# Weight units of a DMA-fed hybrid block kernel: issued by GpSimd's queue instead of SyncE's

## The chip, the cores and the metric

The kernel runs on 8 cores of one Trainium2 chip. All cores run the same program on inputs of their own and exchange nothing. The metric is the device time in microseconds (us) of the slowest core.

## The reference, cut to what matters

One layer of an encoder block is computed for x of shape (1, 256, 2048) in float32. All weight matrices are float32, and every element of them is read once by each core that needs it.

```python
h = _rmsnorm(x, norm_w)
u = einsum('bsd,dn->bsn', h, w_in)            # 2048 x 14848: q, k, v, gates of both branches
aq, ak, av, az, rq, rk, rv, rz, ga, gr = _split_cols(u)
o_a = _window_attention(aq, ak, av, ...)      # chunks of 64 tokens, a window of two chunks
o_r = _retention(rq, rk, rv, gn_w)            # chunkwise retention over all earlier chunks
y_a = (o_a * silu(az)) @ w_br_attn
y_r = (o_r * silu(rz)) @ w_br_ret
x = x + (sigmoid(ga) * y_a + sigmoid(gr) * y_r) @ w_out
```

## The kernel before, in words

Core c computes the output rows of chunk c // 2 (64 tokens). Two cores share a chunk; each reads a differently ordered stream of the weights and writes one half of the output columns.

The weights come as one list of 156 units of 1 MiB each (128 partitions of 8 KiB), named UNITS and numbered u = 0 to 155 here. The text calls them unit 0, unit 1 and so on, so the ninth unit is unit 8. There are 12 "deep" units (k, v and the retention's k, for all tokens; ScalarE and VectorE first split them into a high and a low part, w_hi and w_lo) and 144 "wide" units, which TensorE multiplies as they are. Units 0 to 147 are read from the tensor `stream`, units 148 to 155 from `w_out`. The last unit, 155, is named LAST.

All units go through one ring in the on-chip memory, `w_raw`, with RING = 8 slots; unit u lies in slot u % 8. The order in which units are loaded is the order in which TensorE uses them. In the kernel before SyncE's queue (SP) issues all loads, in order, through the function `load_unit`. For each unit it waits for two things:

- that the slot is free: the work on unit u - 8 is done. For a wide unit TensorE counts `wide_done`; for a deep unit VectorE counts `deep_lo` (L313 and the lines before it).
- that unit u - 3 has landed (IN_FLIGHT = 3), on the semaphore `raw_loaded` of its slot (L310). So at most three units are under way.

The semaphore wait and the issue of a unit together show under L310 and L313 in the trace; the last unit is cut into four pieces of 256 KiB (L318), each with a semaphore of its own, so that TensorE can begin on the first of them.

SP also issues the loads of x, of the tables and of `decay_s` (128 KiB, needed by the retention at unit RET_SCORES_AT, issued in the list of units behind unit Q_T_AT), and at the end the two stores of the output (L337).

GpSimd's queue (POOL) does nearly nothing: it waits for `rstd_ready`, which VectorE raises, and then issues two tiny DMAs (L345) that copy 64 values of `rstd_x` into each half of `rstd_own`.

Of the kernel before, what the change touches and what calls it, by code (L numbers as in the profile page):

```python
# [65 lines left out]
OUT_PARTS, OUT_KT, OUT_NB = 2, 4, NB // 2  # L66
# [5 lines left out]
UNITS = [("deep", n) for n in range(DEEP_UNITS)] + [("wide", n) for n in range(_FIRST_WIDE)]  # L72
# [4 lines left out]
OUT_UNITS = STEPS  # L77
RING = 8
IN_FLIGHT = 3
W_SLOTS = 2  # L80
UNIT_ELEMS = DEEP_KT * NB
# [41 lines left out]
def hybrid_block_kernel(nc, x, stream, w_out, vectors, tables, decay, out):  # L123
# [33 lines left out]
    LAST = len(UNITS) - 1  # L157
# [6 lines left out]
    with ExitStack() as ctx:  # L164
# [8 lines left out]
        def sb(name, shape, offset, dt=F32):  # L173
            size = 4
            for n in shape[1:]:
                size *= n
            return nc.alloc_sbuf_tensor_at(name, shape, dt, offset=offset), offset + (size + 31) // 32 * 32
# [6 lines left out]
        w_raw, _ = sb("w_raw", [P, RING, UNIT_ELEMS], r_ring)  # L184
# [76 lines left out]
        def sem(name):  # L261
            return ctx.enter_context(nc.semaphore(name))


        raw_loaded = [sem(f"raw_loaded{s}") for s in range(RING)]
        wide_done, wide_free = sem("wide_done"), [sem("wide_free0"), sem("wide_free1")]
        deep_hi, deep_lo, deep_done, deep_free = sem("deep_hi"), sem("deep_lo"), sem("deep_done"), sem("deep_free")

        x_loaded = [sem(f"x_loaded{n}") for n in range(3)]
        last_loaded, decay_loaded = [sem(f"last_loaded{k}") for k in range(OUT_KT)], sem("decay_loaded")  # L270
# [24 lines left out]

        block = ctx.enter_context(nc.Block())

        @block.sync
        def _(sp):
            def load_unit(u):  # L300

                if u >= RING:
                    kind, n = UNITS[u - RING]
                    if kind == "wide":
                        sp.wait_ge(wide_done, n + 1)
                    else:
                        sp.wait_ge(deep_lo, 2 * (n + 1))
                if u >= IN_FLIGHT:
                    landed = u - IN_FLIGHT
                    sp.wait_ge(raw_loaded[landed % RING], 16 * (landed // RING + 1))  # L310
                src = stream[u] if u < len(UNITS) - OUT_UNITS else w_out[u - (len(UNITS) - OUT_UNITS)]
                if u < LAST:
                    sp.dma_start(w_raw[:, u % RING, :], src).then_inc(raw_loaded[u % RING], 16)  # L313
                    return

                for k in range(OUT_KT):
                    part = slice(k * UNIT_ELEMS // OUT_KT, (k + 1) * UNIT_ELEMS // OUT_KT)
                    sp.dma_start(w_raw[:, u % RING, part], src[:, part]).then_inc(last_loaded[k], 16)  # L318


            halves = [slice(n * HALF, (n + 1) * HALF) for n in range(2)]
            sp.dma_start(x_s[:, 1, halves[0]], x[P:SEQ, halves[0]]).then_inc(x_loaded[0], 16)
            sp.dma_start(tab[:, :], tables).then_inc(tab_loaded, 16)
            sp.dma_start(vec[:, :], vectors).then_inc(vec_loaded, 16)
            sp.dma_start(x_s[:, 1, halves[1]], x[P:SEQ, halves[1]]).then_inc(x_loaded[1], 16)
            for u in range(DEEP_UNITS):
                load_unit(u)
            sp.dma_start(x_s[:, 0, :], x[0:P, :]).then_inc(x_loaded[2], 16)
            for u in range(DEEP_UNITS, len(UNITS)):
                load_unit(u)  # L330
                if u == Q_T_AT:
                    sp.dma_start(decay_s[OWN, :], decay).then_inc(decay_loaded, 16)

            for part in range(OUT_PARTS):
                cols = slice(part * OUT_NB, (part + 1) * OUT_NB)
                sp.wait_ge(out_ready, part + 1)
                sp.dma_start(out[:, cols], out_s[:, cols]).then_inc(out_stored, 16)  # L337
            sp.wait_ge(out_stored, 16 * OUT_PARTS)

        @block.gpsimd  # L340
        def _(pool):

            pool.wait_ge(rstd_ready, 1)
            for half in range(2):
                pool.dma_start(rstd_own[half * CHUNK:(half + 1) * CHUNK, :], rstd_x[OWN, 1:2]).then_inc(own_loaded, 16)  # L345

        @block.scalar
        def _(act):
            def split_hi(n):

                u = UNITS.index(("deep", n))
                act.wait_ge(raw_loaded[u % RING], 16 * (u // RING + 1))
                for e in range(2):
                    s = 2 * n + e
                    if s >= W_SLOTS:
                        act.wait_ge(deep_done, s - W_SLOTS + 1)
                    nc.scalar.activation(w_hi[:, s % W_SLOTS].rearrange("p k n -> p (k n)"),  # L357
                                         w_raw[:, u % RING, e * WIDE_KT * NB:(e + 1) * WIDE_KT * NB],
                                         ACT.Copy).then_inc(deep_hi, 1)
# [382 lines left out]
        def _(pe):  # L742
# [48 lines left out]
            def wide_products(u, n):  # L791
                pair, c = n // STEPS, n % STEPS
                if c == 0:
                    claim(pair)
                if n == 0:
                    pe.wait_ge(h_ready, 4)
                if n == W_RV[0] * STEPS:
                    for s in uT_ready:
                        pe.wait_ge(s, KT // 2)
                if n == W_BRA[0] * STEPS:  # L800
                    pe.wait_ge(gaT_ready, 2)
                if pair == W_BRR[0] and c % 4 == 0:

                    pe.wait_ge(grT_ready, c // 4 + 1)
                pe.wait_ge(raw_loaded[u % RING], 16 * (u // RING + 1))
                w = w_raw[:, u % RING, :].rearrange("p (k a n) -> p k a n", k=WIDE_KT, a=2)
                acc = wide_acc[pair % 2]
                for k in range(WIDE_KT):
                    kt = c + STEPS * k
                    first, last = kt == 0, kt == KT - 1  # L810
                    if pair in W_RV:

                        for i in range(2):
                            cols = slice(i * RET_V, (i + 1) * RET_V)
                            for a in range(2):
                                h = a * RET_PAIRS + 2 * W_RV.index(pair) + i
                                ins = nc.tensor.matmul(acc[a * CHUNK:(a + 1) * CHUNK, cols],  # L817
                                                       uT[:, kt, h * CHUNK:(h + 1) * CHUNK], w[:, k, a, cols],
                                                       start=(first and i == 0), stop=(last and i == 1))
                        continue  # L820
                    for a in range(2):
                        ins = nc.tensor.matmul(acc[a * CHUNK:(a + 1) * CHUNK, :], own_cols(pair, kt), w[:, k, a, :],  # L822
                                               start=first, stop=last)
                ins.then_inc(wide_done, 1)

            def out_products(u, n):
                part, c = n // OUT_STEPS, n % OUT_STEPS
                acc = wide_acc[(W_OUT + part) % 2]
                if c == 0:
                    claim(W_OUT + part)  # L830

                    pe.wait_ge(res_ready, 1)
                    for a in range(2):
                        nc.tensor.matmul(acc[a * CHUNK:(a + 1) * CHUNK, 0:OUT_NB], tab[OWN, OWN],
                                         res[OWN, a, part * OUT_NB:(part + 1) * OUT_NB], start=True, stop=False)
                if part == 0:

                    pe.wait_ge(mT_ready, 2 * c // OUT_STEPS + 1)
                if u < LAST:
                    pe.wait_ge(raw_loaded[u % RING], 16 * (u // RING + 1))  # L840
                w = w_raw[:, u % RING, :].rearrange("p (k a n) -> p k a n", k=OUT_KT, a=2)
                for k in range(OUT_KT):
                    if u == LAST:
                        pe.wait_ge(last_loaded[k], 16)
                    kt = 2 * c + k % 2 + STEPS * (k // 2)
                    for a in range(2):
                        ins = nc.tensor.matmul(acc[a * CHUNK:(a + 1) * CHUNK, 0:OUT_NB],  # L847
                                               own_cols(W_OUT, kt), w[:, k, a, :],
                                               start=False, stop=(kt == KT - 1))
                ins.then_inc(wide_done, 1)  # L850
# [220 lines left out]
```

## Time and the profile before

| what | value |
|---|---|
| device time, median of 3 runs | 503.63 us (502.23 to 503.73) |
| device time of the profiled execution | 503.78 us |
| span of its slowest core, core 2 | 502.0 us |
| spans of the other cores | 496.5 to 500.9 us |
| TensorE, busy share of the span | 79% |
| VectorE, ScalarE, GpSimd, busy share | 19%, 14%, 0% |
| read from HBM by one core | 165.98 MB |

The span runs from the first to the last instruction of a core. The device time is 1.8 us longer than it in this execution. A busy share is an average over the whole span. The profile was taken on core 2; where a row is of another core, its group says so.

### The profile page before, as it was taken

How to read it: one execution, taken by the hardware profiler on the slowest of the kernel's cores; microseconds unless marked ns; L12 is line 12 of the kernel's file. 1: busy time of each engine (PE TensorE's matmuls, PEld its weight loads, DVE VectorE, ACT ScalarE, POOL GpSimd, SP SyncE). 2: the span in 40 equal slices, each digit the busy share in tenths (PEclk: the TensorE clock that was granted, in tenths of full speed). 3: DMA queues.
4: the chain of work that ended last, by engine and by line, in shares of the span. 5: the costliest groups of instructions: out<-in, count | busy, mean ns of one | idle time of the engine just before them, and what ended most of it. 6: DMA issues, size and time to landing. Idle time of an engine off the chain costs nothing.

```text
span 502.0 us, 4632 instructions; the slowest of 8 cores (496.5 to 502.0 us)
## 1 busy us (share of the span) xinstructions
PE 396.6 (79%) x1952; PEld 182.6 (36%) x1952; DVE 97.0 (19%) x176; ACT 71.9 (14%) x116; POOL 1.4 (0%) x6
## 2 busy tenths in 40 slices
PE   3589778899968977696959999998876676756676
PEld 2353242554515342342515534333323343212143
DVE  1654413442013110101004401011010021210100
ACT  1641210452021210101013211000010000000000
POOL 0000000000000000000000000000000000000000
PEclk9989989899997999898998999999999999999998
DMA  8999999999999999999999999999999999999995
GB/s 199 336 345 338 340 346 338 329 332 337 349 339 349 341 321 345 336 343 337 347 345 322 337 336 348 344 345 347 324 338 339 341 345 341 349 333 334 337 338 181
DMA packets 24068, 166.54 MB, mean 332 GB/s; under 512 B 2864, under 2 KB 3248, under 8 KB 4080
## 3 DMA queue, kind: packets, MB, share of 16 engines
q1 hardware_dynamic: 23984, 166.25, 98.1%
q8 instruction: 15, 0.25, 0.2%
q14 instruction: 5, 0.04, 0.0%
q0 software_dynamic: 64, 0.00, 0.0%
HBM read 165.98 MB, written 0.26 MB: 331 GB/s over the span
## 4 chain that ended last, share of the span: by engine, by line
DMA 84%; PE 13%; DVE 1%; SPq 1%; issue 1%; ACT 0%
DMA w_raw<-stream 81%; PE wide_acc L822 6%; DMA w_raw<-w_out 4%; PE wide_acc L847 1%; PE deep_acc L774 1%; PE deep_acc L776 1%; PE deep_acc L775 1%; PE deep_acc L940 1%; PE mis L926 1%; PE deep_acc L941 1%; PE deep_acc L942 1%; DVE w_lo L486 0%; ACT w_hi L357 0%; PE mis L744 0%; SPq L310 0%
## 5 line engine op out<-in xcount | busy, mean ns | idle before, releaser
L822 PE MATMUL wide_acc<-w_raw,hT_own 128*64 128x512 f32 x704 | 164.0, 605 | 16.8 <-DMA w_raw<-stream 16.8
L822 PEld LDWEIGHTS wide_acc<-w_raw,hT_own 128*64 128x64 f32 x704 | 46.3, 137 | 113.8 <-issue 80.6
L774 PE MATMUL deep_acc<-w_hi,hT_hi 128*128 128x512 f32 x80 | 38.7, 484 | 28.5 <-DVE w_lo L486 28.5
L486 DVE TENSOR_TENSOR w_lo<-w_raw,w_hi 128x1024 fp32r<-128x1024 f32 x24 | 28.5, 1222 | 125.4 <-ACT w_hi L357 125.3
L822 PE MATMUL wide_acc<-w_raw,grT 128*64 128x512 f32 x128 | 31.0, 604 | 18.0 <-DMA w_raw<-stream 17.9
L817 PE MATMUL wide_acc<-w_raw,uT 128*64 128x256 f32 x256 | 31.2, 385 | 17.5 <-DMA w_raw<-stream 17.5
L776 PE MATMUL deep_acc<-w_hi,hT_lo 128*128 128x512 f32 x80 | 36.9, 461 | 0.0
L775 PE MATMUL deep_acc<-w_lo,hT_hi 128*128 128x512 f32 x80 | 36.8, 460 | 0.0
L822 PE MATMUL wide_acc<-w_raw,gaT 128*64 128x512 f32 x128 | 31.0, 605 | 6.6 <-DMA w_raw<-stream 6.6
L357 ACT ACTIVATE w_hi<-w_raw 128x1024 fp32r<-128x1024 f32 x24 | 24.2, 1048 | 69.6 <-DMA w_raw<-stream 65.4
L774 PEld LDWEIGHTS deep_acc<-w_hi,hT_hi 128*128 128x128 f32 x80 | 18.4, 230 | 41.4 <-DVE w_lo L486 19.8
L817 PEld LDWEIGHTS wide_acc<-w_raw,uT 128*64 128x64 f32 x256 | 17.4, 136 | 31.5 <-DMA w_raw<-stream 21.4
L822 PEld LDWEIGHTS wide_acc<-w_raw,grT 128*64 128x64 f32 x128 | 8.0, 136 | 39.2 <-DMA w_raw<-stream 24.9
L847 PE MATMUL wide_acc<-w_raw,mT 128*64 128x256 f32 x128 | 16.8, 415 | 5.6 <-DMA w_raw<-w_out 5.6
L776 PEld LDWEIGHTS deep_acc<-w_hi,hT_lo 128*128 128x128 f32 x80 | 18.4, 230 | 4.7
L775 PEld LDWEIGHTS deep_acc<-w_lo,hT_hi 128*128 128x128 f32 x80 | 18.6, 233 | 4.0
L680 DVE TENSOR_SCALAR uT<-deep_acc,vec 128x512 f32<-128x512 f32 x8 | 6.0, 751 | 69.5 <-PE deep_acc L942 69.5
L822 PEld LDWEIGHTS wide_acc<-w_raw,gaT 128*64 128x64 f32 x128 | 7.8, 136 | 25.8 <-DMA w_raw<-stream 15.2
L847 PEld LDWEIGHTS wide_acc<-w_raw,mT 128*64 128x64 f32 x128 | 10.2, 147 | 12.0 <-issue 4.6
L940 PE MATMUL deep_acc<-aT_hi,x_hi 128*128 128x512 f32 x32 | 14.3, 447 | 0.0
L466 ACT ACTIVATE uT<-deep_acc,vec 128x512 f32<-128x512 f32 x8 | 5.5, 688 | 59.0 <-PE deep_acc L942 59.0
L744 PE MATMUL mis<-tab,x_s 128*128 128x128 f32 x32 | 6.6, 357 | 8.3 <-DMA tab<-tables 6.1
(126 smaller groups left out, 198.4 us busy)
## 6 DMA issues: line engine op xcount, KB each, us to landing
w_raw<-stream SPq DMA_DIRECT2D x148, 1024.0 KB, 9.2
w_raw<-w_out SPq DMA_DIRECT2D x7, 1024.0 KB, 9.5
x_s<-x SPq DMA_DIRECT2D x2, 512.0 KB, 6.0
x_s<-x SPq DMA_DIRECT2D x1, 1024.0 KB, 12.1
w_raw<-w_out SPq DMA_DIRECT2D x4, 256.0 KB, 7.4
out<-out_s SPq DMA_DIRECT2D x2, 128.0 KB, 4.1
tab<-tables SPq DMA_DIRECT2D x1, 146.0 KB, 4.9
decay_s<-decay SPq DMA_DIRECT2D x1, 128.0 KB, 9.9
```

Of the source, the lines that this page charges most:

```text
L357: nc.scalar.activation(w_hi[:, s % W_SLOTS].rearrange("p k n -> p (k n)"), w_raw[:, u % RING, e * WIDE_KT * NB:(e + 1) * WIDE_KT * NB], AC ...
L466: nc.scalar.activation(uT[:, c, :], deep_acc[0][:, :], ACT.Copy, scale=vec[:, V_NORM + c:V_NORM + c + 1]).then_inc(uT_ready[0], 1)
L486: nc.vector.tensor_tensor(w_lo[:, s % W_SLOTS].rearrange("p k n -> p (k n)"), w_raw[:, u % RING, e * WIDE_KT * NB:(e + 1) * WIDE_KT * NB], ...
L680: nc.vector.tensor_scalar(uT[:, c, :], deep_acc[1][:, :], vec[:, V_NORM + c:V_NORM + c + 1], None, ALU.mult).then_inc(uT_ready[1], 1)
L744: return nc.tensor.transpose(dst, src, ident)
L774: nc.tensor.matmul(dst, hT_hi[:, kt, toks], hi, start=(kt == 0), stop=False)
L775: nc.tensor.matmul(dst, hT_hi[:, kt, toks], lo, start=False, stop=False)
L776: ins = nc.tensor.matmul(dst, hT_lo[:, kt, toks], hi, start=False, stop=(kt == KT - 1))
L817: ins = nc.tensor.matmul(acc[a * CHUNK:(a + 1) * CHUNK, cols], uT[:, kt, h * CHUNK:(h + 1) * CHUNK], w[:, k, a, cols], start=(first and i ...
L822: ins = nc.tensor.matmul(acc[a * CHUNK:(a + 1) * CHUNK, :], own_cols(pair, kt), w[:, k, a, :], start=first, stop=last)
L847: ins = nc.tensor.matmul(acc[a * CHUNK:(a + 1) * CHUNK, 0:OUT_NB], own_cols(W_OUT, kt), w[:, k, a, :], start=False, stop=(kt == KT - 1))
L940: nc.tensor.matmul(dst, x_hi[:, t, cols], aT_hi[:, t, :], start=(t == 0), stop=False)
```

## The change

Units 8 to 154 are no longer issued by SP but by POOL, behind its two small DMAs. SP keeps units 0 to 7 and the last one. `load_unit` moves out of SP's block and takes the queue as an argument; its waits and the order among units are unchanged. The 147 units on POOL count their landings on eight new semaphores, `pool_loaded`, and whoever waits for a unit to land (TensorE, ScalarE, the issuing queue) asks `wait_landed`, which picks the semaphore.

SP's list of instructions gets shorter by 147 units, and what it issues between them, `decay_s`, now follows unit 7 directly.

```diff
+        pool_loaded = [sem(f"pool_loaded{s}") for s in range(RING)]
...
+        def by_pool(u):
+
+            return RING <= u < LAST
+
+        def wait_landed(engine, u):
+
+            if by_pool(u):
+                engine.wait_ge(pool_loaded[u % RING], 16 * (u // RING))
+            else:
+                engine.wait_ge(raw_loaded[u % RING], 16 * (u // RING + 1))
+
+        def load_unit(queue, u):
+
+            if u >= RING:
+                kind, n = UNITS[u - RING]
+                if kind == "wide":
+                    queue.wait_ge(wide_done, n + 1)
+                else:
+                    queue.wait_ge(deep_lo, 2 * (n + 1))
+            if u >= IN_FLIGHT:
+                wait_landed(queue, u - IN_FLIGHT)
+            src = stream[u] if u < len(UNITS) - OUT_UNITS else w_out[u - (len(UNITS) - OUT_UNITS)]
+            if u < LAST:
+                loaded = pool_loaded if by_pool(u) else raw_loaded
+                queue.dma_start(w_raw[:, u % RING, :], src).then_inc(loaded[u % RING], 16)
+                return
+
+            for k in range(OUT_KT):
+                part = slice(k * UNIT_ELEMS // OUT_KT, (k + 1) * UNIT_ELEMS // OUT_KT)
+                queue.dma_start(w_raw[:, u % RING, part], src[:, part]).then_inc(last_loaded[k], 16)
...
             for u in range(DEEP_UNITS):
-                load_unit(u)
+                load_unit(sp, u)
             sp.dma_start(x_s[:, 0, :], x[0:P, :]).then_inc(x_loaded[2], 16)
             for u in range(DEEP_UNITS, len(UNITS)):
-                load_unit(u)
+                if not by_pool(u):
+                    load_unit(sp, u)
                 if u == Q_T_AT:
                     sp.dma_start(decay_s[OWN, :], decay).then_inc(decay_loaded, 16)
...
                 pool.dma_start(rstd_own[half * CHUNK:(half + 1) * CHUNK, :], rstd_x[OWN, 1:2]).then_inc(own_loaded, 16)
+            for u in range(RING, len(UNITS)):
+                if by_pool(u):
+                    load_unit(pool, u)
...
-                act.wait_ge(raw_loaded[u % RING], 16 * (u // RING + 1))
+                wait_landed(act, u)
...
-                pe.wait_ge(raw_loaded[u % RING], 16 * (u // RING + 1))
+                wait_landed(pe, u)
```

## Rows read from the trace of the kernel before

**Rows 1.** The page: chain that ended last by engine, and rates in 40 slices.

```profile
DMA 84%; PE 13%; DVE 1%; SPq 1%; issue 1%; ACT 0%
...
GB/s 199 336 345 338 340 346 338 329 332 337 349 339 349 341 321 345 336 343 337 347 345 322 337 336 348 344 345 347 324 338 339 341 345 341 349 333 334 337 338 181
```

**Rows 2.** Waits of SP's queue, whole span: us in total, times, longest.

```profile
SPq L310 <- DMA w_raw<-stream: 387.1, 143, 3.8
...
SPq L313 <- PE wide_acc L822: 1.6, 6, 0.3
```

**Rows 3.** Windows of core 2: engines busy, PEclk, DMA share, GB/s.

```profile
50.00:100.00 50.00, 39.68 (x188) 18.18 (x185) 17.23 (x37) 10.33 (x14) 0.00 (x0) 0.94 1.00 339
...
300.00:400.00 100.00, 84.04 (x410) 34.76 (x408) 8.14 (x11) 6.79 (x9) 0.00 (x0) 1.00 1.00 341
```

**Rows 4.** DMA queues (packets, MB, share) and issues (KB each, us to landing).

```profile
q1 hardware_dynamic: 23984, 166.25, 98.1%
...
q0 software_dynamic: 64, 0.00, 0.0%
...
w_raw<-stream SPq DMA_DIRECT2D x148, 1024.0 KB, 9.2
```

**Rows 5.** Timeline of SP: issues of units 7, 8, 9, 10 and 154.

```profile
29.54 0.33 SPq L313 DMA_DIRECT2D w_raw<-stream  x1
...
32.79 0.33 SPq L313 DMA_DIRECT2D w_raw<-stream  x1
...
35.58 0.33 SPq L313 DMA_DIRECT2D w_raw<-stream  x1
...
38.66 0.33 SPq L313 DMA_DIRECT2D w_raw<-stream  x1
...
485.24 0.33 SPq L313 DMA_DIRECT2D w_raw<-w_out  x1
```

**Rows 6.** POOL's two DMAs on core 2: timeline, durations, landing.

```profile
32.32 1.16 POOL L345 DMA_DIRECT2D rstd_own<-rstd_x  x2 [31.87 <-DVEq L556]
...
L345 POOL DMA_DIRECT2D rstd_own<-rstd_x x2: 516/584/651, 32.3 to 33.0; - x2
...
DMA to landing us min/median/max: 5.4/5.9/6.5
```

**Rows 7.** The same on core 0, with SP's issue of unit 8 there.

```profile
32.22 1.16 POOL L345 DMA_DIRECT2D rstd_own<-rstd_x  x2 [31.77 <-DVEq L556]
...
31.95 0.33 SPq L313 DMA_DIRECT2D w_raw<-stream  x1
```

**Rows 8.** The two DMAs into rstd_own on core 4: landing.

```profile
DMA to landing us min/median/max: 5.9/6.3/6.7
```

**Rows 9.** SP's issue of decay_s.

```profile
L332 SPq DMA_DIRECT2D decay_s<-decay x1: 532/532/532, 75.4 to 75.4; - x1
```

**Rows 10.** Core 2: end of the timeline, and two windows near it.

```profile
488.31 2.82 SPq L318 DMA_DIRECT2D w_raw<-w_out  x4
...
492.31 7.09 PE L847 MATMUL wide_acc<-w_raw,mT 128*64 128x256 f32 x48 [2.07 <-DMA w_raw<-w_out]
...
495.00:496.00 1.00, 1.00 (x6) 0.49 (x5) 0.00 (x0) 0.00 (x0) 0.00 (x0) 0.50 0.59 216
496.00:497.00 1.00, 1.00 (x10) 0.68 (x8) 0.00 (x0) 0.00 (x0) 0.00 (x0) 0.81 0.10 39
```

**Rows 11.** Core 7 (span 500.9 us), the same stretch.

```profile
494.64 3.67 PE L847 MATMUL wide_acc<-w_raw,mT 128*64 128x256 f32 x32 [0.53 <-DMA w_raw<-w_out]
...
496.00:497.00 1.00, 1.00 (x12) 0.70 (x10) 0.00 (x0) 0.00 (x0) 0.00 (x0) 1.00 0.12 42
```

**Rows 12.** VectorE's groups by line: out of and into on-chip memory; and its whole span.

```profile
L486 DVE TENSOR_TENSOR w_lo<-w_raw,w_hi 128x1024 fp32r<-128x1024 f32 x24 | 28.5, 1222 | 125.4 <-ACT w_hi L357 125.3
...
L666 DVE COPY res<-x_s 64x1024 f32<-64x1024 f32 x1 | 0.7, 693 | 0.2 <-DVE rk_s L530 0.2
...
0.00:502.00 502.00, 396.59 (x1952) 182.60 (x1952) 97.04 (x176) 71.91 (x116) 1.37 (x6) 0.97 0.98 332
```

More of the change, by code:

```diff
@@ L296, in hybrid_block_kernel @@
         block = ctx.enter_context(nc.Block())
+        def by_pool(u):
[22 more added lines that the diff above has]
+                queue.dma_start(w_raw[:, u % RING, part], src[:, part]).then_inc(last_loaded[k], 16)
         @block.sync
         def _(sp):
[L300 to L318, printed above, removed]
             halves = [slice(n * HALF, (n + 1) * HALF) for n in range(2)]
@@ L839, in out_products @@
                 if u < LAST:
-                    pe.wait_ge(raw_loaded[u % RING], 16 * (u // RING + 1))
+                    wait_landed(pe, u)
                 w = w_raw[:, u % RING, :].rearrange("p (k a n) -> p k a n", k=OUT_KT, a=2)
```

## The prediction, made before the changed kernel was run

> **What bounds the kernel now.** I read the chain that ended last first: 84% of it is DMA and only 13% TensorE [rows 1]. The reader should see that the kernel is a transfer with work beside it. The second view is the queue that issues the transfers. SP spends 387.1 us in 143 waits for an earlier unit to land, and 1.6 us in 6 waits for TensorE to free a slot [rows 2]. So the limit of three units under way sets each issue, and the ring of eight slots almost never does. The third view asks whether the transfers themselves have gaps. In the windows from 50 to 100 and from 300 to 400 us the 16 DMA engines are busy for a share of 1.00 at 339 and 341 GB/s [rows 3]. There is no gap that a better issue could close. Almost all of it is one queue, SP's, with 166.25 MB [rows 4].
>
> The pace per unit comes from SP's timeline: unit 8 is issued at 32.79 us and unit 154 at 485.24 us, 146 steps in 452.45 us, or 3.10 us a step [rows 5]. A unit takes 9.2 us from issue to landing [rows 4], which is three steps: a unit waits for the two ahead of it and then moves itself. So when SP issues a unit, two are still queued, and this is about 2 x 3.1 = 6.2 us of transfer on the average engine. That is the cover on which everything below rests. I call it 6.2 us, and keep in mind that the 16 DMA engines don't finish together, so that the one furthest ahead has less; half of it, one step or 3.1 us, is the value that I test against.
>
> **The change part by part.** *147 issues leave SP.* They took 0.33 us each [rows 5], 48.5 us of an engine that only waits otherwise. SP was not late before, because its issue starts as the landing is seen. Gain: 0. The reader may expect a gain from a second queue, but no two queues work at once here: POOL has the middle, SP the two ends.
>
> *147 issues come to POOL.* The trace has two DMAs of this kind, of 64 rows of 4 bytes each: 516 and 651 ns, median 584 ns [rows 6]. A unit has 128 rows. From below, the issue costs 0.58 us, if rows cost nothing. If all of it goes by rows, it costs 128/64 x 0.58 = 1.17 us. From above I go by packets: the two small ones make 64 packets on their queue, 32 each, and the units have 23984 / 156, about 150, on theirs [rows 4], so 150/32 x 0.58 = 2.7 us. I take 1.17 us, as rows are what an issue lists. That is 0.84 us later than SP. At 1.17 us it lies inside the cover, even 2.7 us does at 3.1 us, and both are shorter than the 3.10 us in which the next one is due. Cost: 0. If the cover is gone it would be 147 x 0.84 = 123 us, so the claim that it is hidden matters much more than the issue itself. What waits behind POOL's instruction is only the next unit; no other work is on that engine.
>
> *How long a transfer from POOL takes to start.* This is the unknown term. The small DMAs land 5.4 to 6.5 us after issue on core 2, and 5.9 to 6.7 us on core 4 [rows 6, 8]. They move 256 bytes each, so all of it is waiting. Two readings are possible. Either it is the queue: on core 2 they are issued at 32.3 and 33.0 us, unit 7 lands at 38.66 us (that is when unit 10 is issued), and 33.0 + 5.4 to 6.5 gives 38.4 to 39.5 us, so they may have stood in line behind unit 7 [rows 5, 6]. Then POOL's path costs next to nothing more. Or it is a fixed cost of the path, and a unit then takes the 5.9 us and its own 3.1 us, 9.0 us together, against three steps of 9.3 us. Even then three in flight just hold the pace. With core 4's median of 6.3 us it is 9.4 us, a step of 3.13 instead of 3.10 us, and 147 x 0.03 = +5 us; with its maximum of 6.7 us it is 9.8 us, 3.27 a step and +25 us. The lower bound is 0. I take 0, since the small DMAs agree with standing in line and no landing there is earlier than a full engine would allow.
>
> *The first issue by POOL.* POOL must first get `rstd_ready` and issue its two small DMAs. On core 2 it is done with them at 32.32 + 1.16 = 33.48 us, and SP issued unit 8 at 32.79 us [rows 5, 6]; on core 0 it is 33.38 against 31.95 us [rows 7]. So unit 8 leaves 0.7 to 1.4 us late, once. Unit 7 went out at 29.54 us and unit 6 lands at 35.58 us (unit 9's issue) [rows 5], so both are still moving. Cost: 0; without the cover, 1.4 us.
>
> *`decay_s` goes earlier*, from 75.4 us [rows 9] to just behind unit 7 at about 30 us. These are 128 KiB, 0.13 MB / 339 GB/s = 0.4 us, paid at 30 us instead of 75 us. It is used far later. Sum: 0. *Eight more semaphores and another wait name* change no instruction's work: 0.
>
> *The last unit is alone on SP's queue*, while units 153 and 154 are under way on POOL's. Before, everything was in one line, so unit 154 landed ahead of the last one's pieces, and TensorE had only the last piece left when the transfers ended. The small DMAs in the middle of the units say that the engines serve two queues about in order of arrival: 256 bytes waited 5.4 us or more [rows 6]. By this the end stays as it is: 0. The Trainium skill, page "DMA: Bandwidth & Descriptors", section "Queues, rings and completion order", says otherwise: each engine takes packets from the queues in turn, so the last unit would overtake. By that rule unit 154 lands with the last bytes, and TensorE does two units behind them, the 32 matmuls that take 3.67 us on core 7 [rows 11]. The transfers of core 7 are nearly over at 496.4 us (a share of 0.12 in 496 to 497) [rows 11]; 496.4 + 3.67 = 500.1 us in place of 494.64 + 3.67 = 498.3 us, +1.8 us on a span of 500.9, so 502.7 us. Core 2 gets from 492.31 + 7.09 = 499.4 us to about 496.3 + 3.67 = 500.0 us [rows 10], +0.6 us on 502.0 us, 502.6 us. The slowest core would be 0.7 us later. I use 0 and keep 0.7 us as a rival, because the row here is of tiny transfers.
>
> *Sum*: 0 + 0 + 0 + 0 + 0. The profiled execution took 503.78 us, its span 502.0 us and 1.8 us around it; the median of the runs is 503.63 us. I forecast 503.9 us, the profiled time with a little of the tail.
>
> **The rivals.** *A: the small costs are hidden*, 503.9 us, its own range 502.2 to 505.1 us. Chance 0.47.
>
> *B: the two queues are served in turn at the end*, +0.7 us, 504.5 us. For it: the rule above; against it, rows 6. Chance 0.10. It is within what a measurement can tell from no change (0.3%, 1.5 us), as A is.
>
> *C, slower: POOL's transfers start too late for the cover.* The place is every one of the 147 steps, the price 1/3 of what a unit's landing takes beyond 9.3 us. It decides from a fixed cost of 6.2 us on. With core 4's median [rows 8] this is +5 us, 509 us, and with its maximum +25 us, 529 us. For it: nothing in the trace shows that POOL's 6 us are a queue and not a cost of the path, and engines ahead of the others run dry first. Against: on core 2 the median of 5.9 us is still under that point. Chance 0.25.
>
> *D, slower: POOL itself is the limit.* It decides from 3.10 us per issue on, beyond 2.7 us, my highest price; at 3.3 us it is 147 x 0.2 = +29 us, 533 us. A second way to it is VectorE. The copy L666 moves 1024 values in 693 ns where L486 needs 1222 ns for as many [rows 12], so some of VectorE's work runs in a faster mode; if POOL's issue stood still during VectorE's work, with VectorE busy for 97.04 of 502 us, 19% of the issues would wait for half of an instruction of 1.22 us, 147 x 0.19 x 0.6 = 17 us in all, hidden as long as there is cover and +17 us, 521 us, without. The Trainium skill names this, on the page "SBUF — State Buffer", section "Who interferes with whom": VectorE in a mode with two ports shuts GpSimd out of the memory until the instruction ends. The trace has no case of it, as POOL hardly works. Chance 0.08.
>
> *E, faster: POOL's queue moves the bytes at a better pace.* Its small DMAs have 32 packets for 64 rows, while SP's queue has a packet for each row [rows 4], so it packs. The best slices of the page have 349 GB/s against 339 [rows 1, 3]. If all 452 us ran so, it would be 452 x (1 - 339/349) = 13 us less, 491 us; half of it is 497 us. Against it: with a share of 1.00 [rows 3] and rows of 8 KiB there is little to pack. Chance 0.10.
>
> **How the numbers follow.** A and B together are 0.57 for no change; C and D are 0.33 for slower; E is 0.10 for faster. For 8 in 10 the range must reach into C and a little into E: from 501.5 us to 513 us. Left out are D (0.08), the costly part of C (0.06) and most of E (0.06). Since POOL's start is known only between 0 and 25 us, it can't be narrower above.
>
> **What would show it.** If I am right: a DMA share of 1.00 and about 339 GB/s in the windows from 50 to 400 us; POOL's issues of 0.6 to 1.2 us each and its waits on landings near 2 us each; units landing 9.0 to 9.3 us after their issue; the queue named software with about 154 MB. Issues near 2.7 us would put the first price wrong without a cost. C would show as a DMA share under 1.00 with landings over 9.3 us; D as POOL without waits; B as 32 matmuls behind the end of the transfers. What makes me wrong most easily is the start of a transfer on POOL's path, of which no row here shows a large one.

## The result, and the profile after

The changed kernel takes 506.02 us (median of 6 runs, 504.99 to 506.92) against 503.44 us of the kernel before (6 runs, 502.23 to 503.73) on the same chip. The ratio is 1.0064, its 95% interval 1.0048 to 1.0080: slower by 0.64%, 3.2 us. (The two medians lie 2.6 us apart; both figures estimate the same difference, and the interval is 2.4 to 4.0 us.) The profiled execution took 505.77 us, its slowest core, core 7, has a span of 504.0 us, and the others have 501.0 to 503.6 us. Below, a ratio is always that to the kernel before, measured beside it on the same chip, and "us over the kernel before" is the part of the ratio beyond 1 times 503.4 us. An execution in which one die's cores run over 1% longer than the other's is left out of comparisons; that touches only one kernel below, the halves on POOL.

First the page of the kernel after: the chain by engine (it answers to [rows 1]), the queues (packets, MB, share of 16 engines) and the issues with their median to landing [rows 4]; then POOL's issues of the tile `w_raw` (min, median and max ns).

```profile
DMA 85%; PE 6%; issue 5%; DVE 2%; ACT 1%; SPq 0%; POOLq 0%; DVEq 0%
...
q0 software_dynamic: 21232, 154.15, 90.5%
q1 hardware_dynamic: 2816, 12.10, 7.5%
...
w_raw<-stream POOLq DMA_DIRECT2D x140, 1024.0 KB, 8.8
...
L323 POOL DMA_DIRECT2D w_raw<-stream x140: 537/537/560, 33.8 to 466.3; - x140
```

154 MB have moved to POOL's queue. Its issue takes 0.54 us, nearly the same each time, and no more for 128 rows of 8 KiB than for 64 rows of 4 bytes [rows 6]. The kernel is the same kind of kernel as before: 85% of the chain is DMA.

POOL's waits on core 7, in us, times and longest:

```profile
POOL w_raw L323 <- DMA w_raw<-stream: 344.9, 132, 4.9
...
POOL w_raw L323 <- PE wide_acc L837: 17.7, 7, 2.8
```

POOL waits for landings as SP did [rows 2], 2.6 us a time. So POOL isn't the limit. But it is later than SP in each step. Unit 120 is issued at 382.26 us (below) and lands 7.2 us later; unit 123, which waits for that landing, is issued at 390.00 us:

```profile
DMA to landing us min/median/max: 7.2/7.2/7.2
```

By the exact times of the records, POOL's issue starts 0.54 us after the landing that it waits for, and SP's in the kernel before starts 0.06 us after it. These are the medians of units 20 to 149 on all eight cores, and nine in ten lie within 0.01 us of them. So 0.48 us in each step is new, ahead of the issue itself. Windows of core 7 (columns as in [rows 3]):

```profile
50.00:100.00 50.00, 40.45 (x193) 19.09 (x193) 17.60 (x37) 10.45 (x15) 8.61 (x16) 0.93 1.00 339
...
300.00:400.00 100.00, 97.24 (x399) 40.73 (x400) 8.14 (x11) 7.47 (x10) 17.21 (x32) 0.80 0.99 327
```

The first equals the window before, the second is lower (327 against 341 GB/s). TensorE's granted clock is 0.80 there against 1.00 on core 2 before, but that isn't the reason: core 0 of the kernel before had 0.81 and moved 337 GB/s in the same window. Over the eight cores the mean of this window falls from 339 to 332 GB/s. A narrower look finds where engines stood still. These are POOL's issues of units 119 to 123 on core 7; units 121 and 122 share the row with x2, and the one under it is unit 122 alone.

```profile
378.07 0.54 POOL L323 DMA_DIRECT2D w_raw<-stream  x1 [1.94 <-DMA w_raw<-stream]
382.26 0.55 POOL L323 DMA_DIRECT2D w_raw<-stream  x1 [3.65 <-DMA w_raw<-stream]
387.16 1.06 POOL L323 DMA_DIRECT2D w_raw<-stream  x2 [4.35 <-DMA w_raw<-stream]
...
387.69 0.54 POOL L323 DMA_DIRECT2D w_raw<-stream  x1
390.00 0.54 POOL L323 DMA_DIRECT2D w_raw<-stream  x1 [1.78 <-DMA w_raw<-stream]
```

```profile
387.00:388.00 1.00, 1.00 (x12) 0.61 (x9) 0.00 (x0) 0.00 (x0) 0.84 (x2) 0.81 0.99 418
388.00:389.00 1.00, 1.00 (x12) 0.60 (x10) 0.00 (x0) 0.00 (x0) 0.22 (x1) 0.81 0.28 115
389.00:390.00 1.00, 1.00 (x11) 0.61 (x9) 0.00 (x0) 0.00 (x0) 0.00 (x1) 0.81 0.04 8
390.00:392.00 2.00, 2.00 (x18) 1.31 (x16) 0.00 (x0) 0.00 (x0) 0.54 (x1) 0.81 1.01 328
```

Unit 121 waits for unit 118, which was issued at 375.59 us and landed 8.4 us later, at 384.0 us:

```profile
DMA to landing us min/median/max: 8.4/8.4/8.4
```

Yet unit 121 is issued at 387.16 us: POOL was late, not the landing. From the landing to the issue it is 3.12 us on each of the eight cores, in place of 0.54 us. So POOL paused for about 2.6 us, at the same unit on every core. From 388.3 us to 390 us the engines do nearly nothing (a share of 0.28, then 0.04), although unit 121 was issued at 387.16 us. On this core its first bytes come 2.8 us after the issue; that is a long case and not a fixed time, as the experiments with two units under way show.

The first issue on core 2 (rows of POOL, then a window) answers to [rows 5, 6]:

```profile
33.16 1.19 POOL L357 DMA_DIRECT2D rstd_own<-rstd_x  x2 [32.71 <-DVEq L571]
34.34 0.56 POOL L323 DMA_DIRECT2D w_raw<-stream  x1
35.30 0.55 POOL L323 DMA_DIRECT2D w_raw<-stream  x1 [0.40 <-issue]
```

```profile
34.00:35.00 1.00, 0.69 (x3) 0.63 (x4) 0.79 (x2) 0.35 (x1) 0.90 (x2) 1.00 1.01 338
35.00:36.00 1.00, 1.00 (x7) 0.72 (x6) 0.61 (x1) 0.00 (x0) 0.55 (x1) 1.00 0.62 185
36.00:37.00 1.00, 1.00 (x6) 0.75 (x4) 0.00 (x0) 0.00 (x0) 0.00 (x0) 1.00 0.88 191
```

Unit 8 goes out 1.6 us after SP's 32.79 us, and from 35 to 37 us the engines lose 0.38 + 0.12 = 0.5 us. That is one core: in the same windows core 1 and core 7 lose about 0.3 us, and core 4 next to nothing.

The end, on core 7 (answers to [rows 11]; TensorE, then windows) and on core 3 (TensorE, then a window):

```profile
494.74 1.95 PE L862 MATMUL wide_acc<-w_raw,mT 128*64 128x256 f32 x16 [1.75 <-DMA w_raw<-w_out]
497.68 3.67 PE L862 MATMUL wide_acc<-w_raw,mT 128*64 128x256 f32 x32 [0.99 <-DMA w_raw<-w_out]
...
498.00:499.00 1.00, 1.00 (x12) 0.67 (x10) 0.00 (x0) 0.00 (x0) 0.00 (x0) 1.00 1.01 382
499.00:500.00 1.00, 1.00 (x12) 0.69 (x10) 0.00 (x0) 0.00 (x0) 0.00 (x0) 1.00 0.22 77
...
490.23 3.01 PE L862 MATMUL wide_acc<-w_raw,mT 128*64 128x256 f32 x16 [2.76 <-DMA w_raw<-w_out]
494.90 5.08 PE L862 MATMUL wide_acc<-w_raw,mT 128*64 128x256 f32 x32 [1.66 <-DMA w_raw<-w_out]
...
495.00:496.00 1.00, 1.00 (x6) 0.62 (x8) 0.00 (x0) 0.00 (x0) 0.00 (x0) 0.50 0.95 359
```

On core 7 the last 32 matmuls start at 497.68 us, as unit 154 lands, and the last bytes come at 499.7 us, 2.0 us later; before it was 2.4 us, from 494.64 us [rows 11] to 497.1 us. The first piece of the last unit lands 0.25 us after unit 154, where it was 0.66 us before. So unit 154 still lands ahead of the last unit, but the two have moved together: a little of the later transfer gets past the earlier one. On core 3 TensorE waits 2.76 and 1.66 us and then runs at a granted clock of 0.50, the level of 1.2 GHz, and the same 32 matmuls take 5.08 us in place of 3.67 us. Core 2 had such a fall of the clock before, too [rows 10], so it can't be put down to the change.

### The profile page after: what moved, and what is told of

It reads as the page before. It is cut to its first block, busy times and chain, and to the rows that moved or that the text cites. A ratio compares the mean times of both kernels' runs of the same rounds, so it can differ in the third digit from the quotient of the medians.

```text
span 504.0 us, 4632 instructions; the slowest of 8 cores (501.0 to 504.0 us)
## 1 busy us (share of the span) xinstructions
PE 414.0 (82%) x1952; PEld 191.3 (38%) x1952; DVE 97.0 (19%) x176; ACT 72.0 (14%) x116; POOL 80.5 (16%) x153
## 4 chain that ended last, share of the span: by engine, by line
DMA 85%; PE 6%; issue 5%; DVE 2%; ACT 1%; SPq 0%; POOLq 0%; DVEq 0%
DMA w_raw<-stream 79%; DMA w_raw<-w_out 5%; PE wide_acc L837 3%; DVE w_lo L501 1%; PE wide_acc L862 1%; ACT w_hi L372 1%; PE mis L759 1%; PE deep_acc L789 1%; PE deep_acc L790 0%; PE wide_acc L832 0%; PE deep_acc L791 0%; ACT squares L384 0%; DVE hT_own L510 0%; POOLq L306 0%; DVE hT_lo L518 0%
## 5 line engine op out<-in xcount | busy, mean ns | idle before, releaser
L837 PE MATMUL wide_acc<-w_raw,hT_own 128*64 128x512 f32 x704 | 168.6, 621 | 16.1 <-DMA w_raw<-stream 16.1
L323 POOL DMA_DIRECT2D w_raw<-stream x140 | 75.3, 538 | 357.7 <-DMA w_raw<-stream 337.2
L837 PEld LDWEIGHTS wide_acc<-w_raw,hT_own 128*64 128x64 f32 x704 | 47.6, 140 | 115.1 <-issue 86.0
L832 PE MATMUL wide_acc<-w_raw,uT 128*64 128x256 f32 x256 | 37.3, 450 | 8.3 <-DMA w_raw<-stream 8.3
L837 PE MATMUL wide_acc<-w_raw,gaT 128*64 128x512 f32 x128 | 35.4, 705 | 0.0
L832 PEld LDWEIGHTS wide_acc<-w_raw,uT 128*64 128x64 f32 x256 | 20.3, 159 | 25.3 <-DMA w_raw<-stream 13.0
L862 PE MATMUL wide_acc<-w_raw,mT 128*64 128x256 f32 x128 | 15.4, 384 | 7.2 <-DMA w_raw<-w_out 6.5
L837 PEld LDWEIGHTS wide_acc<-w_raw,gaT 128*64 128x64 f32 x128 | 9.6, 155 | 20.6 <-issue 20.6
L955 PE MATMUL deep_acc<-aT_hi,x_hi 128*128 128x512 f32 x32 | 15.7, 492 | 0.0
```

Source lines behind the costliest of these rows:

```text
L323: queue.dma_start(w_raw[:, u % RING, :], src).then_inc(loaded[u % RING], 16)
L955: nc.tensor.matmul(dst, x_hi[:, t, cols], aT_hi[:, t, :], start=(t == 0), stop=False)
```

## The experiments

From these rows I had a theory with three places where the loss lies (the first issue by POOL, its pause, the end), and a rival, an even toll on each unit that POOL issues. The expectations count with a loss of 2.6 us, the difference of the medians. In each kernel `wait_landed` counts the landings of a slot for each queue apart; the cuts below leave that out.

**Units 8 to 110 on POOL.**

```diff
-            return RING <= u < LAST
+            return RING <= u < 111
```

> POOL issues only units 8 to 110 (103 of its 147); SP issues 111 to 155, the end as in the kernel before. Theory, three places: the changed kernel loses its 2.6 us at the first issue by POOL (about 0.4 us), at one pause of POOL between its units 120 and 121 (about 1.5 us), and at the end, where the last unit is alone on SP's queue (about 1 us). Then this kernel keeps the first alone: 503.4 + 0.4 = 503.8 us, and no pause shows. Rival, an even toll: each unit issued by POOL costs 2.6 / 147 = 0.018 us, so 103 of them 1.8 us: 505.2 us.

Measured: 504.63 us (503.47 to 505.75), ratio 1.0040 (1.0024 to 1.0055), 2.0 us over the kernel before. No issue by POOL is late in its trace, as the theory wants, but the time is nearer to the rival's 1.8 us than to 0.4 us.

**The last unit on POOL, too.**

```diff
-            return RING <= u < LAST
+            return RING <= u <= LAST
```

> The last unit goes to POOL as well, so no unit overtakes at the end. Three places: the 1 us of the end is gone, 505.0 us, and TensorE's last 32 matmuls start less than 2 us ahead of the last bytes and not with them; the pause at unit 121 stays. Rival, an even toll: no change, 506.0 us, or a little more because POOL's issue of each of the four pieces takes 0.54 us instead of 0.33.

Measured: 506.06 us (504.26 to 506.72), ratio 1.0064 (1.0050 to 1.0079), the same as the changed kernel. No gain from the end is seen, though one of less than about 1 us could hide in the interval.

**Only units 147 to 154 on POOL.**

```diff
-            return RING <= u < LAST
+            return LAST - 8 <= u < LAST
```

> Only units 147 to 154 are POOL's; everything else, the last unit too, is SP's. Three places: only the end's 1 us is left, 504.4 us. Even toll: 8 x 0.018 = 0.1 us, 503.5 us.

Measured: 503.6 us (502.67 to 506.84), ratio 1.0016 (0.9997 to 1.0035), 0.8 us over the kernel before with an interval from -0.2 to 1.8 us. It holds both expectations, and tells nothing apart.

**Units 16 to 154 on POOL.**

```diff
-            return RING <= u < LAST
+            return 2 * RING <= u < LAST
```

> POOL issues units 16 to 154, so its first issue is far behind its wait for rstd_ready and its two small DMAs. Three places: the gap at the first issue is gone, 506.0 - 0.4 = 505.6 us. If the pause comes with the count of POOL's DMAs (119 + its two small ones issued before unit 121) it moves by 8 units, to between units 128 and 129; if it has to do with the time or with what the other engines do there, it stays at unit 121. Even toll: 139 x 0.018 = 2.5 us, 505.9 us.

Measured: 505.26 us (503.42 to 505.77), ratio 1.0046 (1.0031 to 1.0060), 2.3 us over. The time fits what three places wanted (2.2 us over), and just as well the even toll's 2.5 us. POOL's timeline on core 5 (units 127, 128, then 129 and 130 in one row) has the clear answer on the pause (unit 129 is issued 3.12 us after the landing that it waits for, on all eight cores):

```profile
402.24 0.54 POOL L321 DMA_DIRECT2D w_raw<-stream  x1 [2.72 <-DMA w_raw<-stream]
405.45 0.55 POOL L321 DMA_DIRECT2D w_raw<-stream  x1 [2.67 <-DMA w_raw<-stream]
411.15 1.07 POOL L321 DMA_DIRECT2D w_raw<-stream  x2 [5.15 <-DMA w_raw<-stream]
```

It moved by eight units. From unit 8 to 120 and from unit 16 to 128 POOL issues 113 units; then it pauses. It is the count that matters, not the time or the neighbours' work.

The next four kernels vary the cover: two or four units under way.

```diff
-IN_FLIGHT = 3
+IN_FLIGHT = 2
```

**Two under way, all on SP.**

> The kernel before with two units under way in place of three; a control for the next one. An issue now has one unit, 3.1 us, of transfer behind it. SP's first DMA of the kernel moves its first bytes about 1.8 us after its issue; so most of it should be covered and only engines ahead of the others run dry: 503 to 515 us, a DMA share just under 1.00.

Measured: 566.09 us (562.76 to 570.94), ratio 1.1227 (1.1179 to 1.1275). I had expected 503 to 515 us. One unit of cover is far from enough, even for SP's short issue.

**Two under way, units 8 to 154 on POOL.**

> The changed kernel with two units under way. In its trace the engines stood still from about 388.3 to 390 us on core 7 although POOL had issued unit 121 at 387.16 us, so a transfer needs about 2.8 us from POOL's issue to its first bytes. Theory (the start on POOL's path is longer than on SP's by about 1 us and is hidden by three units under way): now it shows, in each step, at most 147 x 1 us over before_fly2; I expect 30 to 120 us more than before_fly2. Rival (POOL's path has no longer start, it only moves bytes at a slightly worse pace): 2 to 4 us more than before_fly2.

Measured: 593.4 us (592.08 to 596.95), ratio 1.1772 (1.1737 to 1.1806), 27.3 us more than the control, or 27.3 / 147 = 0.19 us for each unit. It is far over the rival's 2 to 4 us and just under the 30 us that I set as the least. The windows from 200 to 300 us, first of SP's kernel, then of POOL's:

```profile
200.00:300.00 100.00, 73.12 (x271) 34.43 (x272) 9.45 (x8) 10.07 (x11) 0.00 (x0) 0.86 0.95 307
```

```profile
200.00:300.00 100.00, 69.39 (x264) 30.65 (x264) 7.08 (x6) 8.96 (x11) 14.52 (x27) 0.90 0.87 282
```

The share falls from 0.95 to 0.87: the engines stand still for longer. All cores agree: from 60 to 540 us their shares are 0.92 to 0.95 on SP and 0.86 to 0.90 on POOL. So POOL's path is later by something that three units under way hide almost in full. But it isn't the time from the issue to the first bytes. Counting packets in these two traces (128 of 8 KiB to a unit, taken in the order of their starts), I find the first packet of a unit 2.2 us after the start of its issue in the median on either queue; nine in ten lie between 1.4 and 3.0 us on SP and between 1.3 and 3.0 us on POOL. What differs is the step before it: from the landing to the issue it is 0.06 us on SP and 0.54 us on POOL here, too. The basis of my expectation was wrong: I had compared POOL's 2.8 us, a long case, with 1.8 us for SP's first DMA, but 1.8 us is the time in the span at which its bytes come. It is issued at 0.74 us, so it took about 1.0 us. The theory's 1 us a step is 0.48 us, of which 0.19 us isn't hidden.

**Four under way, all on SP.**

> The kernel before with four units under way; the control for the next one. There was no gap to close: 503 us, no change, under either theory.

Measured: 505.05 us (504.19 to 507.11), ratio 1.0006 (0.9995 to 1.0017). No change, as expected (on this chip the kernel before took 504.53 us).

**Four under way, units 8 to 154 on POOL.**

> The changed kernel with four units under way, so an issue by POOL has 9.3 us of transfer behind it. Theory of three places: the late first issue and the 3.1 us pause before unit 121 are covered and cost nothing; what stays is the end, 0.5 to 1 us over before_fly4. Rival, an even toll of POOL's queue on the pace: 2.6 us over before_fly4 as now.

Measured: 506.43 us (505.3 to 507.41), ratio 1.0038 (1.0024 to 1.0052); against its control 1.0038 / 1.0006 = 1.0032, 1.6 us where three under way cost 3.2 us. The interval of the 1.6 us is about 0.7 to 2.5 us, so the loss is smaller, but by how much isn't well known. It is over the 0.5 to 1 us of three places and under the rival's 2.6 us, and its interval holds only the first. The pause is not covered in full; this is core 1 (units 120, then 121 and 122), and its window:

```profile
377.75 0.55 POOL L323 DMA_DIRECT2D w_raw<-stream  x1 [3.08 <-DMA w_raw<-stream]
383.26 1.07 POOL L323 DMA_DIRECT2D w_raw<-stream  x2 [4.96 <-DMA w_raw<-stream]
...
384.00:386.00 2.00, 0.89 (x10) 0.29 (x4) 0.00 (x0) 0.00 (x0) 0.33 (x1) 1.00 0.83 250
```

The end of this trace shows more. On core 1 (the last unit's four pieces by SP and their times to landing, then the issue of unit 154 by POOL and its time):

```profile
L328 SPq DMA_DIRECT2D w_raw<-w_out x4: 336/550/593, 485.6 to 487.1; - x4
DMA to landing us min/median/max: 9.0/10.8/10.9
...
483.01 0.54 POOL L323 DMA_DIRECT2D w_raw<-w_out  x1 [2.57 <-DMA w_raw<-w_out]
DMA to landing us min/median/max: 13.5/13.5/13.5
```

The first piece is issued 2.6 us after unit 154 and lands at 485.6 + 9.0 = 494.6 us, unit 154 at 483.0 + 13.5 = 496.5 us. The first piece is 1.0 to 2.0 us ahead of unit 154 on all eight cores; with SP issuing both it is 0.6 to 0.7 us behind it. So with two queues a later transfer does pass an earlier one, and TensorE gets unit 154 late.

Two more kernels asked for all of the places to be gone.

**Units 16 to 110 on POOL, three under way.**

```diff
-            return RING <= u < LAST
+            return 2 * RING <= u < 111
```

> POOL issues units 16 to 110 alone: not the first issue behind its small DMAs, not enough to reach the pause, not the end. Theory of three places: equal to the kernel before, within 0.3 us. Rival, an even toll on each unit that POOL issues: 95 x 0.018 = +1.7 us. This is also the check on the kernel with units 8 to 110, which came out 2.0 us over the kernel before where three places wanted 0.4.

Measured: 504.83 us (504.26 to 505.71), ratio 1.0026 (1.0012 to 1.0040), 1.3 us over the kernel before. Three places alone wanted nothing. The interval, 0.6 to 2.0 us, excludes zero, so as the whole account the theory falls. The rival's 1.7 us fits. (This kernel hands the units back to SP at unit 111, which neither theory prices.)

**Units 16 to 155 on POOL, four under way.**

```diff
-IN_FLIGHT = 3
+IN_FLIGHT = 4
...
-            return RING <= u < LAST
+            return 2 * RING <= u <= LAST
```

> POOL issues units 16 to 155 (the last one too) with four units under way. Three places: the first issue and the end are gone, the pause (now before unit 129) is covered by 9.3 us of transfer, so the time is that of the kernel before with four under way, which was 0.06% over the kernel before: +0.3 us. Rival, an even toll: +2.6 us.

Measured: 504.22 us (502.65 to 506.91), ratio 1.0023 (1.0007 to 1.0039); against SP's kernel with four under way 1.0017, 0.9 us. With an uncertainty of about 1 us, an even toll of 2.6 us is out with four under way, and zero stays possible. It says nothing of a toll that the fourth unit would hide.

Last, the same bytes as twice as many DMAs of half the row length, on either queue.

```diff
-                queue.dma_start(w_raw[:, u % RING, :], src).then_inc(loaded[u % RING], 16)
+                for k in range(2):
+                    half = slice(k * UNIT_ELEMS // 2, (k + 1) * UNIT_ELEMS // 2)
+                    queue.dma_start(w_raw[:, u % RING, half], src[:, half]).then_inc(...)
```

**Halves on POOL, units 8 to 154.**

> The changed kernel, with each unit that POOL issues as two DMAs of 512 KiB (rows of 4 KiB). If the pause comes with a fixed number of DMAs on POOL's queue, 121 with the small ones (2 + 113 units before it was waited for, or 2 + 112), it comes about twice as often: near unit 64 and near unit 121. Each costs about 1 to 1.5 us, and one in every 113 DMAs gives two pauses or three, so 507 to 508 us. If the pause goes by bytes, it stays single, at unit 121, and the time at 506 us apart from 0.54 us of issue more in each step, which is covered.

Measured: 543.55 us (533.75 to 546.47). Only one of the six executions can be compared, 533.75 us, and it has no interval. The pause is where a count of DMAs puts it; this is core 1, the first and the second half of unit 64:

```profile
216.41 0.55 POOL L325 DMA_DIRECT2D w_raw<-stream  x1 [2.10 <-DMA w_raw<-stream]
219.28 0.54 POOL L325 DMA_DIRECT2D w_raw<-stream  x1 [2.33 <-issue]
```

Between the halves nothing is waited for, and POOL stands for 2.33 us: 2 x 56 + 1 = 113 DMAs of weights were out. A second one came within unit 114, 100 DMAs on, on every core. But two pauses don't explain 30 us.

**Halves on SP.**

> The kernel before, with each unit (except the last) as two DMAs of 512 KiB from SP. It is the control for the run with halves from POOL, which took 543.6 us with engines that stood still for no more than 3 us but moved only 307 GB/s. If packets of 4 KiB are simply slower, whoever issues them, this takes about 540 us too. If POOL's queue has a price per packet or per DMA that SP's has not, this stays near 504 to 510 us; an even toll on POOL's units of 1 MiB is then the same thing at half the number of packets, and part of the 2.6 us of the change. No pause is expected, as SP's queue shows none in 155 units.

Measured: 538.42 us (532.95 to 540.03), ratio 1.069 (1.0644 to 1.0736). Windows from 100 to 200 us, first of SP's halves on core 3, then of POOL's on core 4:

```profile
100.00:200.00 100.00, 83.75 (x458) 42.88 (x457) 24.26 (x46) 24.79 (x56) 0.00 (x0) 0.93 1.00 326
```

```profile
100.00:200.00 100.00, 88.20 (x476) 43.52 (x474) 24.26 (x46) 23.47 (x54) 33.21 (x63) 0.94 1.00 326
```

Both have a share of 1.00 at 326 GB/s, against 339 [rows 3]. The eight cores of SP's kernel have 316 to 329 GB/s in this window, cores 4 to 7 of POOL's 319 to 329 GB/s. The halves are slow whoever issues them. Whether it is the shorter rows or the smaller DMAs wasn't told apart. A price of POOL's queue per packet isn't shown.

**The account.** *The pause* is shown, by its count and by its cost. I take the time from the landing of unit 118 to that of unit 134, as the mean of the eight cores of each trace. It is 49.3 to 49.8 us in the four kernels in which POOL doesn't pause there (the kernel before; units 8 to 110, 147 to 154 and 16 to 110 on POOL), and 50.5 to 51.0 us in the three in which it does (the change; the last unit on POOL, too; units 16 to 154): 1.3 us. The pairs of kernels agree: stopping at unit 110, which drops the pause and the end together, is worth 3.2 - 2.0 = 1.2 us or 2.3 - 1.3 = 1.0 us. *The first issue* is worth 3.2 - 2.3 = 0.9 us by one pair and 2.0 - 1.3 = 0.7 us by another. Each of these differences of times is itself uncertain by about 1 us, so the first issue is likely, not shown.

What is left, 1.3 us, stays open. An even toll would put 1.3 x 86 / 95 = 1.2 us of it on the 86 steps from unit 20 to unit 106. The traces don't show it: from landing to landing they take 266.9 and 267.0 us in two kernels of SP, and 265.5 to 267.8 us, 267.1 us in the mean, in five of POOL. The executions differ by up to 2 us there, so a toll isn't excluded either. A part is a wider spread of the cores, as the metric is the slowest one: with units 8 to 110 on POOL the slowest core is 1.5 us over the kernel before and the mean of the eight cores 0.75 us; with units 16 to 110 it is 1.4 and 1.1 us. POOL's 0.48 us a step, of which 0.19 us shows with two under way, is a candidate for the rest; that it is the rest was not shown.

## Why the prediction was right or wrong

The time lies in the range, 501.5 to 513 us, but the likeliest case was no change, 503.9 us, and the kernel is slower by 3.2 us, clear of noise. The side that I gave 0.33 came true.

*What bounds the kernel* was right: DMA, with three units under way as the limit, before and after.

*147 issues leave SP*: right, no gain. *147 issues come to POOL*: hidden, or nearly, as said. The price of 1.17 us was too high: 0.54 us, and it doesn't grow with the rows. My reason, that an issue lists rows, was wrong.

*How late a transfer from POOL is*: this is the step that failed. I saw that SP's "issue starts as the landing is seen" (0.06 us), and let POOL do the same without a reason. It starts its issue 0.54 us after the landing. I looked for the lateness behind the issue instead and took 0 for it, because the small DMAs seemed to stand in line. That 0 was right in size: the first packets come 2.2 us after the issue on either queue. The 0.48 us ahead of the issue are hidden almost in full by three units under way, and 0.19 us of them shows with two. Rival C was the right kind of mechanism, with its price too high (+5 to +25 us). Its point of decision, 6.2 us, was wrong as well: it treats the 16 engines as one. SP's kernel with two under way shows it, as 3.1 us of cover is not enough even for SP and costs 12%. The sign that I named for C, landings over 9.3 us, was wrong, too, and so was the 9.0 to 9.3 us that I named for being right: they fell from 9.2 to 8.8 us. A unit issued 0.48 us later has that much less ahead of it and lands at the same time.

*The first issue by POOL*: the delay was named, but too short for core 2 (0.7 us forecast, 1.6 us measured), as `rstd_ready` came later there. Its cost of 0 was likely wrong: the transfers of core 2 lost 0.5 us, and the pairs of kernels say 0.7 to 0.9 us, with an uncertainty of 1 us.

*The pause* of 2.6 us behind 113 DMAs, worth 1.3 us, was in no step. It is the part of the loss that is shown best. Nothing in the trace of before could show it, as POOL had issued two.

*The last unit alone on SP's queue*: its cost of 0 stands as far as the runs can tell, since putting the last unit on POOL gave nothing, but the reason was too strong. By the rule of the Trainium skill, page "DMA: Bandwidth & Descriptors", section "Queues, rings and completion order", with queues served in turn, the last unit would overtake. With three under way the trace agrees only a little (on core 7 the first piece lands 0.25 us behind unit 154 in place of 0.66 us), and unit 154 doesn't land with the last bytes as rival B had it, but 2.0 us ahead of them. With four under way it agrees: the first piece lands 1.0 to 2.0 us ahead of unit 154. The small DMAs among the units [rows 6] didn't show that, and the size of rival B's +0.7 us was neither shown nor excluded. My reading of 496.4 us as the end of core 7's transfers was early, too: its last bytes come at 497.1 us. That waits at the end can cost more through TensorE's clock (core 3, 5.08 us for 3.67 us of work) was not in the step.

*Rival D* was wrong in both ways. POOL waited 2.6 us in each step. The lock of the page "SBUF — State Buffer", section "Who interferes with whom", of the Trainium skill would have lengthened some issues beside VectorE's work, but on core 7 the longest of 140 took 560 ns against a median of 537, and of the 1176 issues on all cores one took 815 ns and no other over 562. *Rival E* was wrong: 339 GB/s in the same window, before and after.

## What to carry to other kernels

When transfers are the limit and one queue already keeps the engines at a share of 1.00, moving the issue to GpSimd's queue has little to win: ask how long after the landing the new queue starts its issue and how often it stops, not only how long the issue takes. The first of these stands in the trace of any run, as the issue's start less the landing that it waits for. Try the cover by taking one unit from those under way; here it turned a cost of a few tenths of a per cent that is hard to measure into one that is plain. Don't take one core's longest wait for a fixed time. And look at windows of 1 us around the first issue on a new queue, and around any issue that is followed at once by the next.

## What the runs showed of the hardware that I had not expected

GpSimd's queue stops for 2.3 to 2.6 us after 113 DMAs of 128 rows on top of two small ones, in every kernel that got so far, at 8 KiB or 4 KiB a row, and again 100 DMAs on in the one that issued 294. Its issue starts 0.54 us after the landing that it waits for, where SyncE's starts 0.06 us after it. It takes 0.54 us for 64 rows of 4 bytes and for 128 rows of 8 KiB. With two queues a transfer of 256 KiB that was issued 2.6 us after one of 1 MiB landed 1.9 us ahead of it. With two units of 1 MiB under way in place of three, 12% of the time is added, also when SyncE's queue issues them all. And units cut into halves of 512 KiB with rows of 4 KiB move at 316 to 329 GB/s where whole units with rows of 8 KiB move at 338 to 342, with engines busy for a share of 0.99 to 1.00.
